# Swapping the sides of a state-space readout and pooling window by window in a hybrid pooling / S5 block

## The edit

Two things are changed at once.

The readout: y of a group was a product with the 128 x 128 tap matrix and the table F as stationary sides (128 columns of weights) and 16 chunks as the moving side; now the 16 chunks of X and of the entry states are the weights, and the taps and F move, so that the four groups of a quad write four ranges of partitions of a bank. F holds 4 lanes and one more where it held 8 and one; the other half is had by multiplying the entry states by the fourth power (G has two sets) and B by it for the strips, which take five taps and one diagonal matmul where they took three. The diagonal carries the skip term, which VectorE added before. y stays on chip: gelu reads PSUM, eight transposes a half turn it, and glu_w is loaded in another order of rows. Half of the glu bias goes ahead.

The pooling: it goes from the small window to the large, each window released by itself; the differences have two buffers of two parts, stored from ScalarE's queue; the modulation weights have up to seven buffers in place of four, and 36 of the first 48 projection steps stand between their pieces in place of 30.

```diff
@@ -34,14 +34,15 @@
 GB = 16
 NBAT = SG // GB
 QB = GB // GQ
-JP = L + 1
+JL = L // 2
+JP = JL + 1
 NL = OC + 1
 EPS = 1e-6
 NB = 512
 M1 = 3
 NM = SW // 128
...
@@ -277,13 +283,27 @@
         BANKS1 = [((0, 0), (1, 0), (6, 0)), ((2, 0), (3, 0), (6, 256)), ((4, 0), (5, 0), (7, 0))]
         W_TILES = 8 + 4 * (NM - M1 + 1)
         GATE_T0 = 13
-        STEP_N = 25
+        STEP_N = 28
         GATE_PIECES = 2 * KT
         BANKS2 = [((0, 0), (1, 0), (2, 0)), ((3, 0), (4, 0), (5, 0))]
         SPANS = ((X0, NB), (X0 + NB, NB), (0, TC))
         ADA = slice(0, 256)
+
+
+        ADA_AT, ADA_TURN, ADA_HAD = [], [], []
+        for n in range(4 * KT):
+            room = range(7 if n < KT else 5 if n < 3 * KT else 4)
+            last = [max([m for m in range(n) if ADA_AT[m] == i], default=i - 8) for i in room]
+            i = min(room, key=lambda r: last[r])
+            ADA_AT.append(i)
+            ADA_TURN.append(ADA_AT.count(i))
+            ADA_HAD.append(last[i])
         U_DMAS = 16 * 2 * GQ
-        Y_DMAS = 16 * L
+
+        def pd_stored(engine):
+
+            engine.wait_ge(sm("pd_stored0"), 32 * 3)
+            engine.wait_ge(sm("pd_stored1"), 32)
 
...
@@ -505,35 +531,39 @@
 
             pe.wait_ge(sm("cs_ready"), 1)
             pick = ident[:, :].rearrange("p (q c) -> p q c", q=4)[:, :, 0:2]
+            def first_pass(past):
+
+                if past == 0:
+                    pe.wait_ge(sm("rstd_evicted"), 1)
+                    pe.wait_ge(sm("pT_evicted"), 4)
+                if past >= 0:
+                    u_steps1(past // M1, past % M1)
+
             for b in range(4):
                 for k in range(KT):
                     n = KT * b + k
-                    pe.wait_ge(sm(f"ada_loaded{n % 4}"), 16 * (n // 4 + 1))
                     if k == 0 and b > 0:
+                        first_pass(n - STEP_N)
                         pe.wait_ge(sm("mod_ready"), b)
+                    pe.wait_ge(sm(f"ada_loaded{ADA_AT[n]}"), 16 * ADA_TURN[n])
                     for q in range(4):
-                        mm = pe.matmul(ps[32 * q:32 * q + 2, 7, ADA], cs[:, k, :], ada_buf[n % 4][:, q, :],
+                        mm = pe.matmul(ps[32 * q:32 * q + 2, 7, ADA], cs[:, k, :], ada_buf[ADA_AT[n]][:, q, :],
                                        start=k == 0, stop=k == KT - 1)
                     mm.then_inc(sm("ada_used"), 1)
-                    if n == 1:
+                    if n == 4:
                         spread_rms()
-                    if n == 5:
+                    if n == 6:
                         turn_tables()
-                    past = n - STEP_N
-                    if past == 0:
-                        pe.wait_ge(sm("rstd_evicted"), 1)
-                        pe.wait_ge(sm("pT_evicted"), 4)
-                    if past >= 0 and past % 4 < M1:
-                        u_steps1(past // 4, past % 4)
+                    if k > 0 or b == 0:
+                        first_pass(n - STEP_N)
 
                 pe.wait_ge(sm("ada_row_ready"), 4 * (b + 1))
                 for r in range(2):
                     mm = pe.matmul(ps[:, 7, 8 * r:8 * (r + 1)], ada_row[:, 128 * r:128 * (r + 1)], pick,
                                    start=True, stop=True)
                 mm.then_inc(sm("mod_done"), 1)
-            for k in range((4 * KT - STEP_N + 3) // 4, KT):
-                for m in range(M1):
-                    u_steps1(k, m)
+            for past in range(4 * KT - STEP_N, M1 * KT):
+                first_pass(past)
 
...
@@ -637,6 +663,29 @@
                         mm = pe.matmul(ps[:, n, :], brT[:, i, :], w[:, NB * n:NB * (n + 1)], start=i == 0, stop=False)
                 mm.then_inc(sm("unit_used"), 1)
 
+            def glu_bias(first, last):
+
+                if first == 0:
+                    pe.wait_ge(sm("glub_loaded"), 16)
+                    pe.wait_ge(sm("strip_evicted"), NQ)
+                    pe.wait_ge(sm("y_evicted"), NBAT)
+                else:
+                    pe.wait_ge(sm("yT_ready"), 2)
+                for n in range(first, last):
+                    pe.matmul(ps[:, 4 + n, :], ones[0:1, :], glub[0:1, NB * n:NB * (n + 1)], start=True, stop=False)
+
+            def turn_y(half):
+
+                pe.wait_ge(sm("y_evicted"), NBAT // 2 * (half + 1))
+                if half == 0:
+                    pe.wait_ge(sm("brT_ready"), 1)
+                else:
+                    pe.wait_ge(sm("yT_ready"), 1)
+                for t in range(L):
+                    mm = pe.transpose(ps[:, 6 + t // 4, 128 * (t % 4):128 * (t % 4 + 1)],
+                                      ysb[:, t, NQ // 2 * half:NQ // 2 * (half + 1), :].rearrange("p q h -> p (q h)"), ident[:, :])
+                mm.then_inc(sm("y_turned"), 1)
+
             def states(q):
                 s = q % XRING
...
@@ -662,29 +712,38 @@
                     pe.wait_ge(sm("strip_evicted"), q)
 
                 for ri in range(2):
-                    for n, (c0, lane0, lane1, z) in enumerate(TAPS):
+                    for n, (tap, lane0, lane1, z) in enumerate(TAPS):
                         for g in range(GQ):
-                            mm = pe.matmul(ps[32 * g:32 * g + SH, 4, c0:c0 + (lane1 - lane0) * SH], BZ[:, q % 2, g, ri, z:z + SH],
-                                           F[:, q % FRING, g, ri, SH * lane0:SH * lane1], start=ri == 0 and n == 0, stop=ri == 1,
-                                           skip_group_check=True)
+                            pe.matmul(ps[32 * g:32 * g + SH, 4, SH * tap:SH * (tap + lane1 - lane0)], BZ[:, q % 2, g, ri, z:z + SH],
+                                      F[:, q % FRING, g, ri, SH * lane0:SH * lane1], start=ri == 0 and n == 0, stop=False,
+                                      skip_group_check=True)
+                for g in range(GQ):
+                    mm = pe.matmul(ps[32 * g:32 * g + SH, 4, SH * (L - 1):SH * L], ident[0:SH, 0:SH], dm[:, q % 2, g, :],
+                                   start=False, stop=True, skip_group_check=True)
                 mm.then_inc(sm("strip_done"), 1)
 
             def readout(b, first, last):
                 if first == 0:
                     for s in range(2):
                         pe.wait_ge(sm(f"m_loaded{s}"), 16 * L * QB // 2 * (b + 1))
-                    pe.wait_ge(sm("hs_ready"), b + 1)
+                    pe.wait_ge(sm("g_ready"), b + 1)
                     if b > 0:
-                        pe.wait_ge(sm("skipped"), b)
-                for i in range(GQ * first, GQ * last):
-                    q, g = QB * b + i // GQ, i % GQ
+                        pe.wait_ge(sm("y_evicted"), b)
+                for i in range(first, last):
+                    q = QB * b + i
                     s = q % FRING
-                    o = ps[:, 5, OC * i:OC * (i + 1)]
-                    pe.matmul(o, Mt[:, i, :], X[:, q % XRING, g, NC - OC:NC], start=True, stop=False, skip_group_check=True)
-                    pe.matmul(o, F[:, s, g, 0, SH:], H[:, i, 0, :], start=False, stop=False, skip_group_check=True)
-                    mm = pe.matmul(o, F[:, s, g, 1, SH:], H[:, i, 1, :], start=False, stop=True, skip_group_check=True)
-                    if g == GQ - 1:
-                        mm.then_inc(sm("quad_read"), 1)
+
+                    def o(g, c0, cols):
+                        return ps[32 * g:32 * g + OC, 5, 128 * i + c0:128 * i + c0 + cols]
+
+                    for g in range(GQ):
+                        pe.matmul(o(g, 0, 128), X[:, q % XRING, g, NC - OC:NC], Mt[:, GQ * i + g, :], start=True, stop=False, skip_group_check=True)
+                    for w in range(2):
+                        for ri in range(2):
+                            for g in range(GQ):
+                                mm = pe.matmul(o(g, JL * SH * w, JL * SH), G[:, w, GQ * i + g, ri, :], F[:, s, g, ri, SH:],
+                                               start=False, stop=ri == 1, skip_group_check=True)
+                    mm.then_inc(sm("quad_read"), 1)
 
...
@@ -907,13 +971,28 @@
                     act.dma_start(Mt[SH * t:SH * (t + 1), g0:g0 + GQ, :], strip[:, q % 2, :, SH * (L - 1 - t):SH * (2 * L - 1 - t)]) \
                         .then_inc(sm(f"m_loaded{q % 2}"), 16)
 
+            def entry_states(b):
+
+                act.wait_ge(sm("ha_ready"), b + 1)
+                if b > 0:
+                    act.wait_ge(sm("quad_read"), QB * b)
+                act.activation(G[0:64, :, :, :, :].rearrange("p w g ri c -> p (w g ri c)"),
+                               HA[0:64, :, :, :, :].rearrange("p w g ri c -> p (w g ri c)"), ACT.Copy)
+                act.activation(G[64:128, :, :, :, :].rearrange("p w g ri c -> p w (g ri) c"),
+                               HA[64:128, ::-1, :, :, ::-1].rearrange("p w g ri c -> p w (g ri) c"), ACT.Copy).then_inc(sm("g_ready"), 1)
+
             def gelu(b):
-                act.wait_ge(sm("skipped"), b + 1)
```

(117 more changed lines are left out.)

126 lines of the change are left out of this document (71 added, 55 removed).

## The computation

```python
h = _rmsnorm(x, norm_g) * (1.0 + scale) + shift        # shift, scale, gate = silu(c) @ ada_w + ada_b; context alike
proj = h @ in_w                                        # 2048 -> 1024 (pool) + 1024 (ssm) + 2048 (z)
# pooling: 4 groups of 256 channels, centred 2D means of 2, 4, 8, 16 on the 16 x 64 grid
pool_out = concat_g((mean_w(u_pool[g]) - u_pool[g]) @ pool_w[g]) * pool_scale
# S5: 64 groups of 16 channels, each with 64 complex states, forward and backward
hs = scan(a_bar, einsum(u_ssm, b_bar), h0 = last state of the context)
y = Re(C_f hs_f) + Re(C_b hs_b)
y = gelu(y + d_skip * u_ssm)
y1, y2 = split(y @ glu_w + glu_b, 2)
branch = concat([pool_out, y1 * sigmoid(y2)]) * silu(z)
out = rmsnorm(x + gate * (branch @ out_w), final_g)
```

## The kernel as it stood

| what | value |
|---|---|
| time, median of 3 runs | 844.47 us (843.46 to 850.47) |
| span of the profiled execution (slowest core) | 843.7 us |
| cores | 827.1 to 843.7 us |
| TensorE matmul busy | 642.8 us (76%) |
| VectorE busy | 489.7 us (58%) |
| GpSimd busy | 363.2 us (43%) |
| ScalarE busy | 206.1 us (24%) |
| chain that ended last | TensorE 53%, DMA 22%, VectorE 8%, GpSimd 6% |

### One profiled run, no edit

How to read it: one execution, slowest core, us unless ns; L and a number is a source line. 1 busy time by engine, 2 the same in 40 slices (tenths; PEclk the granted TensorE clock), 3 DMA queues, 4 the chain that set the end, 5 groups by cost and what they waited for, 6 DMA issues and landing times.

```text
span 843.7 us, 10019 instructions; the slowest of 8 cores (827.1 to 843.7 us)
## 1 busy us (share of the span) xinstructions
PE 642.8 (76%) x3752; PEld 432.7 (51%) x3752; DVE 489.7 (58%) x661; ACT 206.1 (24%) x405; POOL 363.2 (43%) x444
## 2 busy tenths in 40 slices
PE   2554487888989999997738169767875697989994
PEld 0010144555877788885415049634644594753441
DVE  6978596874514545443666597798389768000104
ACT  3560625352630110110001231102041322001011
POOL 1005674948685000003876199935787691000000
PEclk9985579999999999999859779797788677776998
DMA  8989888794248777749788877799788426744981
GB/s 221 324 214 280 271 266 258 254 263 159 74 100 244 199 217 221 218 120 167 211 241 244 236 182 196 169 216 235 182 183 218 160 66 201 280 137 113 335 293 50
DMA packets 85066, 173.37 MB, mean 205 GB/s; under 512 B 18549, under 2 KB 40309, under 8 KB 84121
## 3 DMA queue, kind: packets, MB, share of 16 engines
q1 hardware_dynamic: 53514, 139.49, 56.8%
q10 hardware_dynamic: 29952, 27.80, 13.8%
q0 software_dynamic: 1552, 5.44, 1.9%
HBM read 155.27 MB, written 13.24 MB: 200 GB/s over the span
## 4 chain that ended last, share of the span: by engine, by line
PE 53%; DMA 22%; DVE 8%; POOL 6%; SPq 4%; issue 4%; ACT 2%; ACTq 1%; DVEq 0%; POOLq 0%
PE ps L482 7%; PE ps L483 7%; PE ps L484 6%; PE ps L637 6%; DMA ada_buf<-in_ada_mod 4%; PE ps L586 4%; DMA w<-in_w_z 4%; DMA x_in<-in_xT 4%; PE ps L626 4%; PE ps L651 3%; DMA BT<-in_b_rows 3%; PE ps L598 3%; POOL hz L1472 3%; SPq L331 2%; PE ps L685 2%
## 5 line engine op out<-in xcount | busy, mean ns | idle before, releaser
L482 PE MATMUL ps<-h,w_hi 128*128 128x512 f32 (+1 forms) x384 | 143.8, 374 | 5.7 <-DVE w_lo L1146 5.5
L483 PE MATMUL ps<-h,w_hi 128*128 128x512 f32 (+1 forms) x384 | 139.6, 363 | 0.0
L484 PE MATMUL ps<-h,w_lo 128*128 128x512 f32 (+1 forms) x384 | 138.5, 361 | 0.0
L1548 POOL TENSOR_TENSOR TG<-BT,PT 128x512 f32<-128x512 f32 x32 | 43.8, 1368 | 200.1 <-DMA BT<-in_b_rows 197.0
L482 PEld LDWEIGHTS ps<-h,w_hi 128*128 128x128 f32 x384 | 74.0, 193 | 36.5 <-issue 21.4
L651 PE MATMUL ps<-X,E 128*128 128x160 f32 x256 | 49.2, 359 | 54.0 <-POOLq L1553 37.6
L586 PE MATMUL ps<-w,h_own 128*128 128x512 f32 x128 | 66.0, 662 | 27.6 <-DMA w<-in_w_z 27.6
L484 PEld LDWEIGHTS ps<-h,w_lo 128*128 128x128 f32 x384 | 74.0, 193 | 11.7
L483 PEld LDWEIGHTS ps<-h,w_hi 128*128 128x128 f32 x384 | 74.2, 193 | 10.5
L515 PE MATMUL ps<-ada_buf,cs 128*2 128x256 f32 x512 | 48.0, 475 | 40.7 <-DMA ada_buf<-in_ada_mod 34.9
L651 PEld LDWEIGHTS ps<-X,E 128*128 128x128 f32 x256 | 46.5, 236 | 60.9 <-issue 59.2
(11 more groups left out here) (246 smaller groups left out, 1236.6 us busy)
## 6 DMA issues: line engine op xcount, KB each, us to landing
ada_buf<-in_ada_mod SPq DMA_DIRECT2D x64, 512.0 KB, 6.9
gate_w<-in_ada_gate SPq DMA_DIRECT2D x32, 512.0 KB, 5.0
w<-in_w_z SPq DMA_DIRECT2D x32, 512.0 KB, 11.9
w<-in_out_w SPq DMA_DIRECT2D x32, 512.0 KB, 11.8
x_in<-in_xT SPq DMA_DIRECT2D x8, 1280.0 KB, 19.6
w<-in_w_pool SPq DMA_DIRECT2D x16, 512.0 KB, 10.5
w<-in_glu_w SPq DMA_DIRECT2D x16, 512.0 KB, 6.4
PT<-p_scr ACTq DMA_DIRECT2D x14, 512.0 KB
```

The source lines that it names most:

```text
L482: pe.matmul(dst, wh, ah, start=start, stop=False, skip_group_check=True)
L483: pe.matmul(dst, wh, al, start=False, stop=False, skip_group_check=True)
L484: return pe.matmul(dst, wl, ah, start=False, stop=stop, skip_group_check=True)
L1548: TT(t0, bt, pt[:, 0:1, :].broadcast_to([128, 2, GQ * 64]), ALU.mult)
```

## Forecast, written ahead of the run

In-order TensorE, waiting in the head and full from 200 to 240 us, and the chain behind the last readout were taken as bounds: 844.5 - 8 (head) - 4 (loop) - 15 (end) = 817.5 us; predicted 818 us, range 804 to 836 us.

## Timing with the edit

New time over old: 0.9856, so faster.

The changed kernel takes 833.06 us (median of 4 runs, 831.15 to 834.91) against 844.41 us for the kernel before on the same chip (median of 4). The ratio is 0.9856, with a 95% interval of 0.9817 to 0.9895: 11.4 us are gained, where 27 us were forecast.

A forecast was written before the change was run, and what follows sets the result against it.

The forecast's parts named there:

- Head: Stretch to 206 us: TensorE work moved into its waits for modulation weights shortens the full stretch behind; gain 8 us.
- six more projection steps: Head: 36 instead of 30 of 48 first-pass steps there; six steps of nine matmuls, about 2 us each, are 12 us.
- the pooling without its store wait: Head: pooling that no longer waits for the store, together with more buffers, gives perhaps 2 us more.
- a wait behind the last piece: Head, after the last modulation piece: TensorE will wait some 6 us for rows needing its result, counted against the gain.
- Loop: 490 to 705 us: VectorE's saving and GpSimd's extra nearly cancel; readout matmuls shrink, DMA takes part back; gain 4 us.
- VectorE's six table products per quad: 490 to 705 us: they shrink from 576 to 320 columns, from about 1.05 us each, nearly cancelled by GpSimd's extra work.
- GpSimd was to work 1.5 us more per quad: 490 to 705 us: about 1.5 us extra GpSimd work per quad, nearly cancelling VectorE's saving; TensorE waits for GpSimd 37.6 us.
- End, up to the glu: From the last readout at 726 us: shorter readout and no wait for y, less turning y; gain 13 + 4 - 2 = 15 us.
- the shorter readout: Last readout, 726 to 744 us: eighty matmuls with 16-column weights take 5 us instead of 18 us; gain 13 us.
- the wait for y: Ahead of the glu: TensorE's 3.7 us wait for y goes, counted as 4 us gained.
- everything behind the readout: After the last readout: all of it is on the chain to the end, so the 15 us gain counts in full.
- The rival that I named: Loop: GpSimd sets the pace, 1.5 to 2 us more in 16 quads cost 30 us, time 850 us; slower 0.04.

## Afterwards

### Why the forecast had the sign and missed the size

The forecast was 818 us, from 8 us gained in the head, 4 us in the loop and 15 us in the end. Measured were 833.06 us against 844.41 us. The change as a whole gained 11.4 us, and the main cause of that gain is the readout with swapped sides and y kept on chip: from the first product of the output projection to the first of the glu it is 33.1 us instead of 56.2 us, 23.1 us less. With the readout change alone it is 35.9 us. Two things inside the same change took most of it back.

- **Head: +5.8 us instead of -8 us. This step failed most.** I took TensorE's holes between the modulation pieces as waits for weights that six more projection steps would fill (12 us; products of 0.36 us overlap, 212 of them took 39.84 us where TensorE was full, so nine take 1.7 us), added 2 us for the pooling without its store wait, and took off 6 us for a wait behind the last piece. The last two prices were fair: that wait is 7.3 us on every core, and the pooling part without the six steps brought about 3 us. The waits for the earlier rows of h stood at nothing in the sum.

  But a step needs a row of h, which ScalarE and VectorE make, and TensorE works in order: a step whose row is late also holds back the modulation pieces behind it, and with them the next rows. On the slowest core TensorE waited 26.8 us for rows of h, 10.8, 4.7 and 4.1 us of it for first rows of the earlier groups. In the median core its waits for weights fell from 18.1 to 7.4 us between 95 and 240 us, those for rows of h rose from 1.2 to 22.2 us, and its idle time in all from 23.7 to 30.0 us, about as much as the projection ended later. The last modulation product came at 211.6 us and not at 203.2 us, and from 200 to 240 us TensorE was busy for 32.6 us of 40 instead of 39.8. With only the places of the steps put back, and with them the loads of their weights, the projection ended at 392.6 us instead of 402.1 us, and the kernel had a ratio of 0.9761 (0.9703 to 0.9818) to the one before instead of 0.9856 (0.9817 to 0.9895). So the 36 interleaved steps, where there had been 30, cost about 9.5 us at the end of the projection; what else the pooling part changes brought 2.8 us against the readout change alone (395.4 us) and 3.7 us against the kernel before. Part of the 9.5 us is the granted clock, which was 0.87 from 200 to 240 us with 36 steps and 1.00 with 30.
- **VectorE beside GpSimd.** I counted no price for running them at the same time. VectorE was busy 38.3 us instead of 26.1 us between 60 and 100 us, for 39 instructions in place of 35, and three sums of 256 columns took 3.65 us instead of 1.53 us. The Trainium skill, "SBUF — State Buffer", section "Who interferes with whom", states that a VectorE instruction with two inputs in SBUF contends with a GpSimd instruction that reads SBUF; the trace agrees. This overlap, with VectorE's new order, makes the first low part of h late (112.8 us instead of 105.4 us; 109.7 us with the old order), and with the old places of the steps TensorE still waited 15.0 us for that row. It was not the cause of the later projection, though: that wait was made up for, and with the old pooling put back and the new steps kept, VectorE was free again (26.2 us) and the projection ended still later, at 405.9 us. Nor was it VectorE's order, which I held for the cause first: with the differences of the first quarter put back ahead of the sums of the second, and nothing else, it moved the end of the projection by 1.7 us.
- **Loop: -7.0 us instead of -4 us.** Right in sign: with the readout change alone the loop was as short (299.9 us against 306.6 us), so it is the readout part. The terms were off on both sides. VectorE's six table products per quad became 13 us shorter in all where their columns suggest 45 us, and its other work in the loop grew, so it was busy for 238 us in the loop and not 235 us. GpSimd was to work 1.5 us more per quad, 24 us in all, and worked 5 us more (222 instead of 218 us). TensorE had 29 us less to do in the loop (185 instead of 214 us, median cores), but only 7 us of that came out: on the slowest cores its waits for GpSimd rose from 37.6 to 47.4 us, and those for VectorE's table from 9.7 to 25.8 us. Which of the readout part's pieces gave the 7 us, no run separates.
- **End, up to the glu: right in its terms, with one left out.** I counted 13 us for the shorter readout, 4 us for the wait for y, and 2 us against it for turning. In the median core the readout went from 15.9 to 2.8 us (18 us on the slowest), the wait from 4.2 to 0.4 us, and the turn cost 0.9 us. What was missing is the clock for the work around it: the same eight bias records took 3.7 us instead of 6.9 us and the same 56 records of output products 25.2 us instead of 28.8 us, 6.8 us in all. Before, the granted clock fell from 1.00 to 0.50 on all eight cores 2.5 to 5.8 us after the first product of the last readout; after, it stayed at 1.00 from the readout to the bias. The mean of the stretch was 0.76 and became 0.96. That the short readout is what spares the clock is my reading of the order of events; no run changed the clock alone.
- **End, from the glu on: a term that was missing.** I took everything behind the readout to move up as it stood. But keeping y on chip needs the glu weights in another order of rows, and this load moved 207 GB/s at a DMA share of 0.52. The glu took 39.1 us instead of 30.0 us and what follows 3.6 us more. With the rows read in their stored order and nothing else changed, the glu took 29.4 us and the whole from the glu to the last product 64.0 us instead of 77.8 us. Putting 2 MB of other loads behind the weights left the stretch at 77.5 us, at a lower granted clock on five cores; what those 2 MB cost is not settled. It is the eight blocks in the slowest dimension of the load, and not rows that lie scattered in memory: a packet of the new order took 151 ns, less than the 195 ns of the stored order, but eight were in flight at a time for 76% of the stretch from 726 to 748 us (nine for 21%), where there were up to 16 with the stored order. The Trainium skill, "DMA: Bandwidth & Descriptors", section "Why a DMA increments its semaphore by 16 and not by 1", states that a transfer uses the largest number of engines up to 16 that divides the slowest dimension of both sides; the packets agree.

The rival that I named, GpSimd setting the pace of the loop for 30 us more, did not come. That the time of 833 us still lies between the 804 and 836 us that I gave is luck: losses of 13.8 us in the head and 12.7 us from the glu on that I hadn't seen were partly covered by 8 us in the stretch before the glu and 3 us in the loop that I hadn't counted.

### What to carry to other kernels

Before filling an in-order engine's holes with other work, ask what that work waits for: a step that depends on a slower producer turns a short hole into a block of everything behind it, and takes away the filler for the next stage. Compare the rate at which the new places ask for inputs with the rate at which they are made. When a layout change reorders the rows of a load, look at the shape of its source, and keep the 128 rows as its slowest dimension, for instance by laying the weights out in the wanted order beforehand (not run here); the DMA share in the window of that load tells at once. The profile of one change with two parts reads best stage by stage over all cores: here losses of about 10 us and 13 us were hidden in a gain. And when a long stretch of small products goes away, look at the granted clock of the work behind it.

### What the runs showed of the hardware

- Loads of 512 KB with 128 rows of 4 KB in 8 blocks of 16 rows moved at 207 GB/s with the engines busy for 0.52 and eight packets in flight for most of the time, where weights that were all read as blocks of 128 rows reached 340 GB/s at 0.99 in a later window (core 4). A packet of the blocked order took 151 ns against 195 ns. Its issue took 598 ns instead of 327 ns.
- VectorE's products of 320 columns took 762 to 1,019 ns each in the loop, hardly less than those of 576 columns (995 to 1,096 ns): the six per quad gained 13 us in all (100.5 to 87.5 us busy), not the 45 us that their columns suggest. What keeps them up was not tried; GpSimd is busy for 222 us of the 300 us of the loop.
- Products with 16 columns of weights that go to four ranges of output partitions overlap: 160 records of the last readout took 2.8 us, where 96 records with 128 columns of weights had taken 18 us. Part of that is the granted clock, 1.00 in this stretch (the 2.4 GHz level) against 0.57 before (mostly the 1.2 GHz level). Before the clock fell, the old form's pairs of records started every 0.22 us; 48 pairs at that pace would be about 10.7 us, an estimate, so some 8 us of the 15 us belong to the new form.
- The granted clock fell to 0.50 on all eight cores of the kernel before while TensorE worked without a pause through the old readout's products (16 moving columns each), and it stayed there for 13.7 to 20.5 us. Just ahead of them it was 1.00.
